# Chunks of 32 rows in four column groups, and scattered sums kept in PSUM, in a top-4-of-32 MoE layer

**Profile.** How to read it: one execution, slowest core, us unless ns; L and a number is a source line. 1 busy time by engine, 2 the same in 40 slices (tenths; PEclk the granted TensorE clock), 3 DMA queues, 4 the chain that set the end, 5 groups by cost and what they waited for, 6 DMA issues and landing times.

```text
span 1207.3 us, 14555 instructions
## 1 busy us (share of the span) xinstructions
PE 1089.7 (90%) x5111; PEld 443.3 (37%) x5112; DVE 413.7 (34%) x557; ACT 221.0 (18%) x310; POOL 91.4 (8%) x30
## 2 busy tenths in 40 slices
PE   4888988789999999999999999999999999999996
PEld 1766756533333333332233223332323333333332
DVE  0576777632223222222222222222222222222324
ACT  2667634500100000001001000001000000010002
POOL 0146643100000000000000000000000000000000
PEclk8899999999999999999999999999999999999999
DMA  8977753787999999999999999999999997999993
GB/s 338 397 287 290 252 215 153 306 340 296 422 422 422 422 422 422 422 422 422 422 422 422 423 422 422 422 422 422 422 422 422 422 422 280 422 422 422 422 421 154
DMA packets 71560, 456.35 MB, mean 378 GB/s; under 512 B 8182, under 2 KB 9178, under 8 KB 19226
## 3 DMA queue, kind: packets, MB, share of 16 engines
q1 hardware_dynamic: 69024, 453.15, 91.7%
q10 hardware_dynamic: 2522, 3.01, 0.8%
HBM read 455.08 MB, written 1.05 MB: 378 GB/s over the span
## 4 chain that ended last, share of the span: by engine, by line
PE 51%; DMA 22%; DVE 11%; SPq 9%; ACT 5%; issue 2%; DVEq 0%
PE ps L706 23%; DMA late<-in_w_gu 18%; PE ps L731 14%; SPq L328 9%; DVE w_lo L1128 4%; PE ps L693 3%; DMA ring<-in_w_gu 2%; DVE area L1311 2%; DVE area L1308 1%; DVE area L1305 1%; PE ps L717 1%; ACT area L999 1%; DMA ring<-in_ada_w 1%; ACT area L1003 1%; PE ps L491 1%
## 5 line engine op out<-in xcount | busy, mean ns | idle before, releaser
L706 PE MATMUL ps<-ring,area 128*64 128x512 f32 x1848 | 418.6, 598 | 20.1 <-DMA ring<-in_w_gu 16.9
L706 PEld LDWEIGHTS ps<-ring,area 128*64 128x64 f32 x1848 | 127.7, 137 | 300.7 <-issue 238.8
L1334 DVE TENSOR_TENSOR merged<-merged,ps 128x2048 f32<-128x2048 f32 x33 | 75.5, 2287 | 372.5 <-PE ps L693 372.5
L999 ACT ACTIVATE area<-area 128x512 f32<-128x512 f32 x33 | 20.8, 630 | 568.4 <-DVE area L1305 568.4
L1305 DVE TENSOR_SCALAR area<-ps 128x512 f32<-128x512 f32 x33 | 22.8, 692 | 288.5 <-PE ps L706 288.5
L1128 DVE TENSOR_TENSOR w_lo<-ring,w_hi 128x1024 fp32r<-128x1024 f32 x42 | 106.1, 2552 | 40.7 <-ACT w_hi L846 40.7
L731 PE MATMUL ps<-late,area 128*64 128x512 f32 x512 | 113.4, 595 | 5.2 <-ACT area L1003 5.2
L1065 POOL TENSOR_TENSOR vu<-merged,spread 128x1024 f32<-128x1024 f32 x1 | 2.4, 2351 | 980.3 <-DVE merged L1389 980.3
L706 PE MATMUL ps<-late,area 128*64 128x512 f32 x264 | 63.1, 599 | 9.3 <-DMA late<-in_w_gu 9.3
L693 PE MATMUL ps<-ye,area 64*128 64x512 f32 x272 | 67.6, 615 | 0.7 <-issue 0.7
L731 PE MATMUL ps<-area 128*64 128x512 f32 x272 | 62.1, 598 | 5.6 <-ACT area L1003 5.6
(11 more groups left out here) (219 smaller groups left out, 971.5 us busy)
## 6 DMA issues: line engine op xcount, KB each, us to landing
ring<-in_w_gu SPq DMA_DIRECT2D x224, 1024.0 KB, 25.4
late<-in_w_dn SPq DMA_DIRECT2D x64, 1024.0 KB, 25.9
late<-in_w_gu SPq DMA_DIRECT2D x32, 1024.0 KB, 26.2
area<-in_w_dn SPq DMA_DIRECT2D x32, 1024.0 KB, 25.9
ring<-in_ada_w SPq DMA_DIRECT2D x24, 1024.0 KB, 7.1
const<-in_w_dn SPq DMA_DIRECT2D x16, 1024.0 KB, 27.1
vu<-in_w_dn SPq DMA_DIRECT2D x16, 1024.0 KB, 27.4
ring<-in_w_in SPq DMA_DIRECT2D x14, 1024.0 KB, 9.4
```

The lines of the kernel that those rows point to most:

```text
L706: last = mm(o, xg[:, kk % 4, (kk // 4) * CAP:(kk // 4 + 1) * CAP], slot_at(at)[:, c0:c0 + BANK], start=False, stop=(kk == GU_UNITS - 1))
L1334: V.tensor_tensor(yacc[:, :, :], yacc[:, :, :], ps[:, TURN:8, :].rearrange("p (t h) n -> p t (h n)", t=TT), ALU.add)\
```

**Timings so far.**

| what | before |
|---|---|
| median of 3 runs | 1215.36 us (1215.01 to 1217.42) |
| profiled execution: its own time, its span | 1208.89 us, 1207.3 us |
| TensorE matmul busy | 1089.7 us, 90% of the span |
| VectorE busy | 413.7 us, 34% |
| ScalarE busy | 221.0 us, 18% |
| granted TensorE clock, mean | 0.985 |
| read from HBM | 455.08 MB, 378 GB/s over the span |
| chunks (accumulations on VectorE) | 33 |

**Task.**

```python
def moe(h, router_w, router_b, w_gu, b_gu, w_dn, b_dn):     # h: 256 x 1024
    logits = xt @ router_w + router_b
    top_v, top_i = lax.top_k(logits, 4)
    gates = jax.nn.softmax(top_v, axis=-1)
    ...
    def expert_block(args):
        xb, e = args
        gu = xb @ w_gu[e] + b_gu[e]                          # w_gu[e]: 1024 x 2048
        gate, up = jnp.split(gu, 2, axis=-1)
        gate = jnp.minimum(gate, 7.0)
        up = jnp.clip(up, -7.0, 7.0)
        act = (up + 1.0) * gate * jax.nn.sigmoid(1.702 * gate)
        return act @ w_dn[e] + b_dn[e]                       # w_dn[e]: 1024 x 1024
    ...
    y = jax.ops.segment_sum(yr * row_gate[:, None], row_tok, num_segments=256)
```

**Change tried.** The chunk has 32 rows instead of 64. Gate/up outputs lie in four column groups of 32, each with 256 columns of gate beside 256 of up in one bank; gathering and down products use four column groups as well. The down products leave two partial sums in two of the groups each, and the scatter adds them, with each gated pick repeated four times. The four scattered outputs stay in four PSUM banks, cleared once ahead of the experts, and every scatter adds to them; the sum in SBUF and the additions on VectorE are gone. ScalarE and VectorE read the sum from PSUM at the end. The down units now hold 256 rows of the weights each. The order in which the queue asks for units, the slots and what releases them are as they were.

```diff
-CAP = 64
+CAP = 32
+REST = 64
 MAX_CHUNKS = EXPERTS + SEQ * TOP_K // CAP
...
-                src = w_dn[0, e, half * BANK:(half + 1) * BANK, :].rearrange("(p i) n -> p (i n)", i=4)
-                sp.dma_start(slot_at(at), src[:, rest * SLOT_W:(rest + 1) * SLOT_W]).then_inc(unit_in[at], 16)
+                src = w_dn[0, e, 2 * i * P:2 * (i + 1) * P, :].rearrange("(p i) n -> p (i n)", i=2)
+                sp.dma_start(slot_at(at), src).then_inc(unit_in[at], 16)
...
             def gather(g):
                 for t in range(TT):
-                    for h in range(2):
-                        last = mm(ps[CAP * h:CAP * h + CAP, GATHER, :], pick[:, t, :],
-                                  x_sb[:, t, h * BANK:(h + 1) * BANK], start=(t == 0), stop=(t == TT - 1))
+                    for q in range(4):
+                        last = mm(ps[32 * q:32 * q + 32, GATHER, 0:256], pick[:, t, :],
+                                  x_sb[:, t, q * 256:(q + 1) * 256], start=(t == 0), stop=(t == TT - 1))
...
+            def both(w, q):
+                return w.rearrange("p (b f) -> p b f", b=2)[:, :, q * 256:(q + 1) * 256]
+            def hidden(q):
+                return ps[32 * q:32 * q + 32, HIDDEN, :].rearrange("s (b f) -> s b f", b=2)
...
+            def clear_sums():
+                pe.wait_ge(s["ye_clear"], 1)
+                for n in range(4):
+                    mm(ps[:, SUM + n, :], ident[EXPERTS:REST, :], ye[EXPERTS:REST, :], start=True, stop=True)
+
             def scatter(n, end=False):
                 pe.wait_ge(m["ye_ready"], n + 1)
                 pe.wait_ge(m["pickT_ready"], n + 1)
-                pe.wait_ge(m["acc_ready"], n + 1)
                 for t in range(TT):
                     for h in range(2):
-                        last = mm(ps[:, TURN + 2 * t + h, :], pickT[CAP * h:CAP * h + CAP, t * P:(t + 1) * P],
-                                  ye[CAP * h:CAP * h + CAP, :], start=True, stop=True)
+                        last = mm(ps[:, SUM + 2 * t + h, :], pickT[REST * h:REST * h + REST, t * P:(t + 1) * P],
+                                  ye[REST * h:REST * h + REST, :], start=False, stop=True, skip_group_check=True)
...
             def gate_up(g, e):
-                    for o, c0 in outs:
-                        last = mm(o, xg[:, kk % 4, (kk // 4) * CAP:(kk // 4 + 1) * CAP], slot_at(at)[:, c0:c0 + BANK],
+                    for q in range(4):
+                        last = mm(hidden(q), xg[:, kk % 2, (kk // 2) * CAP:(kk // 2 + 1) * CAP], both(slot_at(at), q),
                                   start=False, stop=(kk == GU_UNITS - 1))
                     last.then_inc(m["gu_used"], 1)
...
             def down(g, e, parity):
-                    half, rest = u // 2, u % 2
-                    for r in range(2):
-                        lhs = actT[:, 2 * rest + r, half * CAP:(half + 1) * CAP]
-                        for h in range(2):
-                            last = mm(ps[CAP * h:CAP * h + CAP, DOWN, :], lhs,
-                                      slot_at(at)[:, r * D + h * BANK:r * D + (h + 1) * BANK],
-                                      start=(u == 0 and r == 0), stop=(u == DN_UNITS - 1 and r == 1))
+                    for h in range(2):
+                        for i in range(2):
+                            to = REST * h + CAP * i
+                            last = mm(ps[to:to + CAP, DOWN, :], actT[:, i, u * CAP:(u + 1) * CAP],
+                                      slot_at(at)[:, i * D + h * BANK:i * D + (h + 1) * BANK],
+                                      start=(u == 0), stop=(u == DN_UNITS - 1))
...
-            def accumulate(n):
-                V.tensor_tensor(yacc[:, :, :], yacc[:, :, :],
-                                ps[:, TURN:8, :].rearrange("p (t h) n -> p t (h n)", t=TT), ALU.add)\
-                    .then_inc(m["acc_ready"], 1)
...
-                accumulate(g)
                 picks(g + 1, e, c)
                 activate(g)
```

More of the change, by code:

```diff
@@ L30 @@
                       ("band0", len(WINDOWS) * SEQ), ("band1", len(WINDOWS) * P), ("before", P),
-                      ("slot", CHUNKS * P), ("expert", EXPERTS), ("row_of", EXPERTS + 1), ("before_e", EXPERTS + 1), ("passed", CHUNKS - 1),
+                      ("slot", CHUNKS * CAP), ("expert", EXPERTS), ("row_of", EXPERTS + 1), ("before_e", EXPERTS + 1), ("passed", CHUNKS - 1),
                       ("chunk", LIST)):
@@ L135, in build @@
         rank = sb("rank", [P, TT, EXPERTS + 1])
-        nchunk = sb("nchunk", [EXPERTS, 4])
+        nchunk = sb("nchunk", [EXPERTS, CHUNKS])
         over_by = sb("over_by", [EXPERTS, LIST])
@@ L156, in build @@
         band1 = k("band1").rearrange("p (g t) -> p g t", t=P)
-        slot = k("slot").rearrange("p (c s) -> p c s", s=P)
+        slot = k("slot").rearrange("p (c s) -> p c s", s=CAP)
         gates = area[:, :].rearrange("p (t n) -> p t n", t=TT)
@@ L179, in build @@
         h2T = vu.rearrange("p t n -> p (t n)").rearrange("p (b t) -> p b t", t=SEQ)
-        yspread, yacc = vu, merged
+        yspread = vu
         hot = area[:, 1408:1664].rearrange("p (t r e) -> p t r e", t=TT, r=TOP_K)
         hotg = area[:, 1664:1920].rearrange("p (t r e) -> p t r e", t=TT, r=TOP_K)
-        pick = area[:, 0:128].rearrange("p (t s) -> p t s", t=TT)
+        pick = area[:, 0:TT * CAP].rearrange("p (t s) -> p t s", t=TT)
         pickg = area[:, 128:384].rearrange("p (t s) -> p t s", t=TT)
[L186 to L191, removed]
+        xg = area[:, 384:640].rearrange("p (i r) -> p i r", i=2)
+        xg_m = area[:, 640:896].rearrange("p (i r) -> p i r", i=2)
+        g_min, g_sig = area[:, 1408:1664], area[:, 1920:2176]
+        u_clip, g_act, act_sb = area[:, 2432:2688], area[:, 2944:3200], area[:, 3456:3712]
+        actT = area2[:, 3072:3328].rearrange("p (i r) -> p i r", i=2)
+        xt = area2[:, 0:256]
         pickT = area2[:, 4096:4352]
@@ L200, in build @@
         x2T_ps = ps[:, 0:4, :].rearrange("p (t k) (b n) -> p t (k b) n", t=TT, n=P)
-        GATE, UP, GATHER, DOWN, TURN, XTURN = range(6)
+        HIDDEN, TURN, GATHER, DOWN, SUM = range(5)
+        y_sum = ps[:, SUM:8, :].rearrange("p (t h) n -> p t (h n)", t=TT)
         const_in, rows_in, x_in, poolw_in, router_in, bias_in = map(
@@ L224, in build @@
                  "act_step", "out_done", "rank_ready", "y0_squared", "y1_spread", "shift_ready", "logit0_done",
-                 "logit0_ready", "logits_here", "ada_done", "half_scattered", "y0_spread", "max_here", "ysum_ready")
+                 "logit0_ready", "logits_here", "ada_done", "half_scattered", "max_here", "sum_spread")
         s = {n: sem(n) for n in names}
@@ L229, in build @@
                  "gmin_ready", "sig_ready", "u_ready", "gact_ready", "act_ready", "turned", "actT_ready", "dn_used",
-                 "ye_ready", "pick_turned", "pickT_ready", "scattered", "acc_ready")
+                 "ye_ready", "pick_turned", "pickT_ready", "scattered")
         m = {n: sem(n) for n in names}
@@ L330, in down @@
             def down(e, parity, i):
-                at, half, rest = dn_slot(parity, i)[0], i // 2, i % 2
-                src = w_dn[0, e, half * BANK:(half + 1) * BANK, :].rearrange("(p i) n -> p (i n)", i=4)
-                sp.dma_start(slot_at(at), src[:, rest * SLOT_W:(rest + 1) * SLOT_W]).then_inc(unit_in[at], 16)
+                at = dn_slot(parity, i)[0]
+                src = w_dn[0, e, 2 * i * P:2 * (i + 1) * P, :].rearrange("(p i) n -> p (i n)", i=2)
+                sp.dma_start(slot_at(at), src).then_inc(unit_in[at], 16)
             def free_at_first(n):
@@ L442, in keep_busy @@
                 for _ in range(products):
-                    mm(ps[:, GATHER, :], ident, x_sb[:, 0, 0:BANK], start=True, stop=True)
+                    mm(ps[:, TURN, :], ident, x_sb[:, 0, 0:BANK], start=True, stop=True)
             def spread_over(n, bank):
@@ L639, in _ @@
             for t in range(TT):
-                last = mm(ps[0:EXPERTS, 4, 0:1], mask[:, t, :], ones[:, 0:1], start=(t == 0), stop=(t == 1))
+                last = mm(ps[0:EXPERTS, TURN, 0:1], mask[:, t, :], ones[:, 0:1], start=(t == 0), stop=(t == 1))
             last.then_inc(s["count_done"], 1)
@@ L648, in _ @@
             pe.wait_ge(s["nchunk_ready"], 1)
-            mm(ps[0:1, 5, 0:EXPERTS + 1], nchunk[:, 0:1], k("before_e")[0:EXPERTS, :], start=True, stop=True)
-            mm(ps[0:1, 5, EXPERTS + 1:2 * EXPERTS + 1], nchunk[:, 0:1], ident[0:EXPERTS, 0:EXPERTS],
+            mm(ps[0:1, SUM + 1, 0:EXPERTS + 1], nchunk[:, 0:1], k("before_e")[0:EXPERTS, :], start=True, stop=True)
+            mm(ps[0:1, SUM + 1, EXPERTS + 1:2 * EXPERTS + 1], nchunk[:, 0:1], ident[0:EXPERTS, 0:EXPERTS],
                start=True, stop=True).then_inc(s["base_done"], 1)
-            mm(ps[0:EXPERTS, 4, 8:9], k("before_e")[0:EXPERTS, 1:EXPERTS + 1], nchunk[:, 0:1], start=True, stop=True)\
```

(123 more changed lines are left out.)

**Outcome.** The edit cost 5.9% of the run time.

The changed kernel takes 1286.83 us, median of 5 runs (1284.87 to 1293.67), beside 1215.01 us of the kernel before (1213.53 to 1217.42, 5 runs): a ratio of 1.0588, 95% interval 1.0562 to 1.0614, 71.8 us slower.

What follows compares the result with a forecast made beforehand. Transfers at 422 GB/s were taken to set the expert stage's pace. Stops at two-chunk experts +50, three chunks +20, old stall -10, end -9 give +51 us on 1215: 1266 us, range 1240 to 1300.

Steps and rivals of the forecast that it cites:

- TensorE's halved work buys nothing in itself: Expert stage: transfers take 29.8 us per expert, TensorE 27.6 us a chunk, so halving its work per chunk gains nothing.
- How many experts have a second chunk: Expert stage, 1024 routed tokens over 32 experts: 13 or 14 experts estimated with two chunks, one with three.
- 3.6 us for each of them, some 50 us in all: At each expert with two chunks of 32, the queue runs dry: 3.6 us each, some 50 us added.
- The restart: At each such stop, data flow again about 1.8 us after the gate/up slot's release; part of the 3.6 us.
- 20 us for the expert with three chunks: At the one expert over 64 tokens, a whole chunk of about 17 us adds to the stop: 20 us.
- 10 us of the old stop gone: Kernel before, 995 to 1005 us: transfers stop at an expert with more than 64 tokens; about 10 us saved.
- 9 us saved at the end: From the last transfer to the span's end, 21.6 us before, including a 7.1 us down pass: some 9 us saved.
- the routing is more even than thought: Expert stage: most experts at 32 tokens or under, 19 us of savings outweigh few stalls, 1205 us; faster given 7%.

**Why the prediction was right, and where its terms were off.**

The prediction was 1266 us, slower, in 1240 to 1300; it took 1286.8 us, 71.8 us more than before where 51 were forecast. The direction and the mechanism held: the transfers set the pace at 422 GB/s, and every expert with more than one chunk of 32 stops them, because a second pass over the gate/up slots keeps the next expert's units from being asked for. This is the main cause. With the down weights asked for ahead of the gate/up weights, so that the queue has work while the slots are held, and with every chunk kept, the changed kernel took 1242.3 us, 44.5 us less. With one chunk for each expert (the rest of the tokens left out) it took 1190.5 us, 96.4 us less, and its trace has no dry stretch in the expert stage behind 260 us.

- **That TensorE's halved work buys nothing in itself.** Held, but for the end. The kernel with one chunk for each expert ends 16.8 us of span before the kernel before the change. Of that, 10.4 us are transfer time not lost (31.3 against 20.9 us, counted from 216 us to the last weights), nearly all of it the old stop at the expert with over 64 tokens, and 6.4 us the shorter end. A gate/up unit takes 0.86 us instead of 1.72, four column groups against two. By the Trainium skill, TensorEngine Tiling (Array Packing), section Theoretical Speedup, a dimension of 32 or less allows up to twice the factor of 64 or less. This trace agrees.
- **How many experts have a second chunk.** 13 or 14 with two and one with three were estimated; the 46 chunks are 12 with two and one with three.
- **3.6 us for each of them, some 50 us in all.** This is the term that was mis-sized: it measured 80.5 us. For the dry stretch alone 3.6 us was right where the clock is full, 3.57 to 3.61 us in five of eleven cases, and in part by luck. The restart was put at 1.8 us and takes 1.2 (the first slot is free at 422.81 us, the first packet in flight at 423.99); against that, the down unit takes 1.07 us instead of 0.9, and 0.5 us between the last packet and TensorE's start were not in the sum. Three things were missing. The largest: the transfers lose 1.0 to 2.6 us more around each of the eleven stops, beside the dry stretch itself, 19.9 us in all. The old stop showed this, with 10.3 us lost where 7.2 were dry. Second, in the other six cases the granted clock was at its lower level (1.2 GHz) for part of the stop, and they were dry for 4.90 to 5.22 us; the windows around one of them:

```profile
320.00:325.00 5.00, 2.53 (x24) 0.35 (x16) 0.72 (x4) 0.00 (x0) 0.00 (x0) 0.97 0.62 259
325.00:330.00 5.00, 4.71 (x28) 1.33 (x30) 0.00 (x0) 0.60 (x1) 0.00 (x0) 0.69 0.09 13
```

  and the chain in them, with 1.93 and 2.20 us where the full clock had 1.07 and 1.72:

```profile
325.29 1.93 PE ps L741 x8
327.22 2.20 PE ps L718 x16
```

  TensorE had been busy for 2.53 of the 5 us before, as it waited for one weight unit after the other. Six times 1.4 us are 8.6 us. Third, the second expert: its down weights are asked for ahead of its gate/up weights at the start, so nothing stands behind the latter, and the queue was dry for 10.3 us, in windows:

```profile
280.00:285.00 5.00, 3.83 (x42) 1.14 (x34) 0.91 (x3) 0.60 (x2) 0.00 (x0) 1.00 0.15 64
285.00:290.00 5.00, 4.13 (x39) 1.50 (x41) 2.74 (x9) 0.91 (x3) 0.00 (x0) 1.00 0.00 0
290.00:295.00 5.00, 5.00 (x40) 1.50 (x36) 0.00 (x0) 0.60 (x1) 0.00 (x0) 1.00 0.40 143
```

  From 216 to 300 us the changed kernel loses 32.5 us, the kernel before 20.0 and the changed one with one chunk for each expert 19.2. Together 68.0 + 12.5 = 80.5 us where 50 stood.
- **20 us for the expert with three chunks.** 21.5 us lost. A whole chunk stands between two stops; the chain of the kernel after shows it, from the last down unit to the first gate/up unit of the third chunk:

```profile
1058.14 1.07 PE ps L741 x8
1059.21 1.72 PE ps L718 x16
1060.93 1.92 PE ps L705 x8
1062.84 5.33 PE ps L718 x48
...
1071.21 3.64 PE ps L741 x32
1074.85 1.72 PE ps L718 x16
```

- **10 us of the old stop gone.** 10.3 us.
- **9 us saved at the end.** 7.1 us: 13.6 us from the last weights to the end, instead of 20.7. The last down unit takes 1.11 us there, not a pass of 7.1:

```profile
1251.56 27.41 DMA vu<-in_w_dn
...
1279.02 1.11 PE ps L741 x8
...
1280.26 0.51 issue
1280.76 1.28 ACT L807
```

- **The rival, that the routing is more even than thought**, would have needed few second chunks; there were 14 further ones.

A rival that came up behind the result was the granted clock, 0.896 instead of 0.985. It is a companion and not the cause: it was lowest, 0.842, in the fastest kernel of all, that with one chunk for each expert, and with the queue's order changed the time fell by 44.5 us at a clock of 0.891. Its price in the stops is 8.6 us by the dry stretches. One of the six bears this out: with an extra product behind each gate/up unit, which held the clock at 1.00 there, the stop of 5.22 us was 3.58. For the kernel as a whole no run isolates it, since that extra product made TensorE itself too slow (1425.5 us). The Trainium skill, TensorE: Matmul & The Clock Gate, section HAM oscillation — how this bites in real kernels, tells of a kernel with few rows whose waits for transfers between bursts send the clock down again and again; the waits there are about 3 to 5 us. This trace agrees in that the clock falls again and again in the expert stage, but here no wait for a transfer in that stage was longer than 1.4 us.

What stays open: why the rate is below 422 GB/s on both sides of a stop; how the terms divide in executions of median time, as the two profiled ones lie 13 us wider apart than the medians; and the spread of 9 us between runs of the changed kernel. One cost of the change lies hidden at the start of the stage. Clearing the four PSUM sums takes 7.1 us there, at a granted clock of about 0.5, the first gate/up product starts at 255.9 us instead of 245.5, and up to 262 us 18.7 us are lost instead of 10.6. With one chunk for each expert the kernel has the same delay (19.1 us lost), but then loses 0.1 us up to 300 us where the kernel before loses 9.4, so that it costs nothing in the sum; no run leaves the clearing out.

**What to carry to other kernels.**

Where transfers set the pace, ask of a smaller tile not what it saves on the engine but how often it makes a pass over buffers that the next transfers need: here 14 further passes cost 96.4 us, while the busy shares of TensorE and VectorE fell. The price of such a pass is the time from the last transfer that may already be asked for to the first buffer set free, and some more for the lower rate around it. It falls if work that needs no free buffer stands in the queue behind, but only if the pass does not itself wait for that work (44.5 us with the next expert's down weights there instead of the expert's own). An experiment that makes an engine busier to hold its clock must be costed like any other load first.

**What the runs showed of the hardware that was not expected.**

The queue restarts within about 1.2 us: the first gate/up unit of the second pass is used at 422.8 us (421.95 + 0.86), the next packet is in flight at 423.99 us, and the rate is back at 424 GB/s in the window from 425 us. The old stop restarts alike, at 1004.35 us after a slot set free at 1003.2. And TensorE's granted clock falls in a stage in which the engine never waits for more than 1.4 us at a time by its list of waits. Its busy share does not tell the clock: at 69% busy it was 0.81 in one stretch of 100 us and 0.88 in another.

```profile
300.00:400.00 100.00, 77.28 (x592) 21.83 (x586) 17.84 (x55) 10.54 (x25) 0.00 (x0) 0.91 0.94 391
...
500.00:600.00 100.00, 69.35 (x434) 14.74 (x430) 11.30 (x33) 6.38 (x15) 0.00 (x0) 0.81 1.01 422
...
800.00:900.00 100.00, 68.62 (x470) 16.55 (x474) 11.19 (x33) 6.98 (x16) 0.00 (x0) 0.88 0.97 401
```
